# A written order of the threads' ticks in the two phases of a decoder step

## The diff under test

Two strings give the order of the ticks for phase 1 and phase 2, one letter for each tick: A is `ab`, C `ci`, S `scan`; a, b, c, o, n, x are `a2`, `b2`, `cp`, `out`, `n2`, `norm`. `places` turns a string into a list of places for each thread, and `merged` takes such a list where there is one. All engines use the same strings, in all steps; threads that a step lacks are left out of it, and threads that no string names (`am`, and `d`, the down projection beside phase 1 of step 8) stay evenly spread. POOL's order of the weights follows. Two waits are added, on ACT before GAM is taken from EX and on DVE before the convolution writes U.

```diff
-STEP2 = {"norm": (0.0, 0.5), "n2": (0.45, 1.0)}
+THREADS = {"A": "ab", "C": "ci", "S": "scan", "a": "a2", "b": "b2", "c": "cp", "o": "out", "n": "n2", "x": "norm"}
+PHASE1 = (
+    "AASCSCSACSSCSSCCSSCSSSSSSSSAASSASSSSSSSSSCSSSSSAASSAASSCSCSSCSSSSCACSSASSCSASASCSCC"
+)
+PHASE2 = (
+    "aboaoobaxbboaxbxoxbxabboxbnobbnbnxcbnobbocnxxboxnabocbobxnccocnobbbaabnnbaanb"
+)
+
+
+def places(order):
+
+    at = {}
+    for i, c in enumerate(order):
+        at.setdefault(THREADS[c], []).append((i + 0.5) / len(order))
+    return at
+
+
+STEP1, STEP2 = places(PHASE1), places(PHASE2)
...
-    at = {n: spans.get(n, (0.0, 1.0)) for n in names}
-    return [n for _, n in sorted(((at[n][0] + (k + 0.5) / TICKS[n] * (at[n][1] - at[n][0]), n) for n in names for k in range(TICKS[n])), key=lambda x: x[0])]
+    def place(n, k):
+        at = spans.get(n, (0.0, 1.0))
+        return at[k] if len(at) == TICKS[n] else at[0] + (k + 0.5) / TICKS[n] * (at[1] - at[0])
+    return [n for _, n in sorted(((place(n, k), n) for n in names for k in range(TICKS[n])), key=lambda x: x[0])]
...
-                order += projection_order(s, 0, ("ab", "ci"))
+                order += projection_order(s, 0, ("ab", "ci"), STEP1)
...
-                order += projection_order(l * NTB + NTB, q, ("d", "ab", "ci"))
+                order += projection_order(l * NTB + NTB, q, ("d", "ab", "ci"), STEP1)
...
-                    weave(ab=pe_ab(pe, s), ci=pe_ci(pe, s), scan=pe_scan(pe, s - 1))
+                    weave(STEP1, ab=pe_ab(pe, s), ci=pe_ci(pe, s), scan=pe_scan(pe, s - 1))
...
+        act.wait_ge(*c_act.of("ex", s))
         act.copy(flat(GAM).unsqueeze(2), EX[:, :, 64:65]).then_inc(*c_act.up("gam", s))
...
+        if s:
+            dve.wait_ge(*a_dve.of("y", s - 1))
         dve.wait_ge(*a_act.of("xa", s))
```

More of the change, by code:

```diff
@@ L953, in tensor_program @@
                 if s == 0:
-                    weave(ab=pe_ab(pe, s), ci=pe_ci(pe, s))
+                    weave(STEP1, ab=pe_ab(pe, s), ci=pe_ci(pe, s))
                 elif s == s0:
-                    weave(d=pe_d(pe, q0 - 1), ab=pe_ab(pe, s), ci=pe_ci(pe, s))
+                    weave(STEP1, d=pe_d(pe, q0 - 1), ab=pe_ab(pe, s), ci=pe_ci(pe, s))
                 else:
-                    weave(ab=pe_ab(pe, s), ci=pe_ci(pe, s), scan=pe_scan(pe, s - 1))
+                    weave(STEP1, ab=pe_ab(pe, s), ci=pe_ci(pe, s), scan=pe_scan(pe, s - 1))
                 if s == s0:
@@ L1400, in scalar_program @@
                 if s == 0:
-                    weave(ab=act_ab(act, s), ci=act_ci(act, s))
+                    weave(STEP1, ab=act_ab(act, s), ci=act_ci(act, s))
                 elif s == s0:
-                    weave(d=act_d(act, q0 - 1), ab=act_ab(act, s), ci=act_ci(act, s))
+                    weave(STEP1, d=act_d(act, q0 - 1), ab=act_ab(act, s), ci=act_ci(act, s))
                     act.wait_ge(*f_pe.of("d", q0 - 1, 7, 2))
                 else:
-                    weave(ab=act_ab(act, s), ci=act_ci(act, s), scan=act_scan(act, s - 1))
+                    weave(STEP1, ab=act_ab(act, s), ci=act_ci(act, s), scan=act_scan(act, s - 1))
                 if s == s0:
@@ L1897, in vector_program @@
                 if s == 0:
-                    weave(ab=dve_ab(dve, s), ci=dve_ci(dve, s))
+                    weave(STEP1, ab=dve_ab(dve, s), ci=dve_ci(dve, s))
                     dve_state(dve, l)
                 elif s == s0:
-                    weave(d=dve_d(dve, q0 - 1), ab=dve_ab(dve, s), ci=dve_ci(dve, s))
+                    weave(STEP1, d=dve_d(dve, q0 - 1), ab=dve_ab(dve, s), ci=dve_ci(dve, s))
                     dve_state(dve, l)
                 else:
-                    weave(ab=dve_ab(dve, s), ci=dve_ci(dve, s), scan=dve_scan(dve, s - 1))
+                    weave(STEP1, ab=dve_ab(dve, s), ci=dve_ci(dve, s), scan=dve_scan(dve, s - 1))
                 if s == s0:
```

## What the kernel has to compute

```python
for l in range(DEPTH):
    mod = (cs @ ada_w[l] + ada_b[l])[:, None, :]
    sh1, sc1, g1, sh2, sc2, g2 = jnp.split(mod, 6, axis=-1)
    h = rmsnorm(x, norm1_g[l]) * (1.0 + sc1) + sh1
    p = h @ w_in[l]                                   # 1024 -> 3456
    pa_x, pa_y, pb_q, pb_f, pb_v, pb_g, pc = jnp.split(p, offsets, axis=-1)
    ya = rglru_mixer(pa_x, pa_y, ...)                 # width 256, elementwise recurrence
    yb = hgrn2_mixer(pb_q, pb_f, pb_v, pb_g, ...)     # 6 heads of 64, chunks of 64 tokens
    yc = rwkv7_mixer(pc, ...)                         # 6 heads of 64, delta rule
    x = x + g1 * ((jnp.concatenate([ya, yb, yc], axis=-1) * mix_beta[l]) @ w_out[l])
    h = rmsnorm(x, norm2_g[l]) * (1.0 + sc2) + sh2
    x = x + g2 * swiglu(h, w_gate, w_up, w_down)      # 1024 -> 2816 -> 1024
return rmsnorm(x, final_g)
```

## The kernel as it stood

| | |
|---|---|
| median of 3 runs | 2840.22 us (2838.0 to 2846.15) |
| profiled execution | 2846.95 us |
| its span on the slowest core | 2845.3 us (cores 2812.7 to 2845.3) |
| PE busy | 2290.9 us, 81% |
| DVE busy | 1456.9 us, 51% |
| ACT busy | 1187.1 us, 42% |
| POOL busy | 483.8 us, 17% |
| mean granted TensorE clock | 0.918 |

### One profiled run, no edit

How to read it: one execution, slowest core, us unless ns; L and a number is a source line. 1 busy time by engine, 2 the same in 40 slices (tenths; PEclk the granted TensorE clock), 3 DMA queues, 4 the chain that set the end, 5 groups by cost and what they waited for, 6 DMA issues and landing times.

```text
span 2845.3 us, 57912 instructions; the slowest of 8 cores (2812.7 to 2845.3 us)
## 1 busy us (share of the span) xinstructions
PE 2290.9 (81%) x24096; PEld 1473.4 (52%) x24096; DVE 1456.9 (51%) x2866; ACT 1187.1 (42%) x2503; POOL 483.8 (17%) x912
## 2 busy tenths in 40 slices
PE   1666877877877799979996777787787769999998
PEld 0455665655655344534444666665665634454443
DVE  3287687687687332212115767666666732222222
ACT  1355566566565122112214646656656622222321
POOL 0410210210211122211231110110110112222200
PEclk9778988988988899989997988998898989999999
DMA  7964443543444677972584342342242356797521
GB/s 194 212 201 144 153 149 116 161 146 119 160 132 115 182 159 161 204 196 74 124 212 134 99 123 84 93 131 97 79 135 83 86 141 126 140 219 241 164 91 59
DMA packets 175284, 401.19 MB, mean 141 GB/s; under 512 B 18608, under 2 KB 79664, under 8 KB 175024
## 3 DMA queue, kind: packets, MB, share of 16 engines
q0 software_dynamic: 84960, 235.46, 33.1%
q1 hardware_dynamic: 88912, 157.83, 17.7%
q10 hardware_dynamic: 1152, 4.19, 0.4%
HBM read 355.47 MB, written 94.90 MB: 158 GB/s over the span
## 4 chain that ended last, share of the span: by engine, by line
PE 61%; DVE 15%; DMA 10%; ACT 10%; issue 2%; SPq 0%; POOL 0%; DVEq 0%; POOLq 0%; ACTq 0%
PE PS L69 61%; DVE BIG L84 7%; ACT BIG L72 6%; DMA wbf<-w_in_bf 3%; DVE BIG L90 3%; DMA w_in_bf<-wbf 3%; ACT BIG L75 2%; DVE BIG L93 2%; DMA BIG<-ada_w 2%; ACT HBF L72 1%; DVE XO L90 1%; DMA XN<-xend 1%; DMA XN<-h 1%; ACT L72 1%; DVE XN L84 1%
## 5 line engine op out<-in xcount | busy, mean ns | idle before, releaser
L69 PE MATMUL PS<-BIG,wbf 128*128 128x512 bf16 x3168 | 704.0, 381 | 21.2 <-DVE BIG L84 15.4
L69 PE MATMUL PS<-BIG 64*64 64x64 bf16 (+3 forms) x12256 | 403.0, 204 | 203.8 <-ACT BIG L75 126.0
L84 DVE TENSOR_TENSOR BIG<-BIG,PS 128x384 bf16<-128x384 bf16 (+2 forms) x400 | 241.2, 621 | 594.0 <-PE PS L69 516.9
L69 PEld LDWEIGHTS PS<-BIG,wbf 128*128 128x128 bf16 x3168 | 307.2, 98 | 388.2 <-DVE BIG L84 15.9
L69 PE MATMUL PS<-HBF,wbf 128*128 128x256 bf16 x3456 | 446.1, 286 | 64.3 <-DMA wbf<-w_in 33.8
L69 PEld LDWEIGHTS PS<-BIG 64*64 64x64 bf16 (+1 forms) x12256 | 295.0, 113 | 384.3 <-ACT BIG L75 155.4
L1978 POOL DMA_DIRECT2D wbf<-w_in_bf x378 | 202.9, 537 | 1255.7 <-PE PS L69 1170.3
L69 PEld LDWEIGHTS PS<-HBF,wbf 128*128 128x128 bf16 x3456 | 336.4, 102 | 139.4 <-DMA wbf<-w_in 42.7
L72 ACT ACTIVATE BIG<-PS 128x512 f32<-128x512 f32 (+1 forms) x304 | 162.2, 551 | 577.3 <-PE PS L69 577.2
L84 DVE TENSOR_TENSOR BIG<-BIG 128x192 f32<-128x192 f32 (+4 forms) x560 | 299.5, 566 | 48.1 <-ACT BIG L72 31.4
L75 ACT CAST BIG<-PS 128x384 bf16<-128x384 f32 (+2 forms) x448 | 186.3, 441 | 232.7 <-PE PS L69 227.4
(11 more groups left out here) (87 smaller groups left out, 2153.0 us busy)
## 6 DMA issues: line engine op xcount, KB each, us to landing
wbf<-w_in_bf POOLq DMA_DIRECT2D x378, 256.0 KB, 3.3
BIG<-ada_w SPq DMA_DIRECT2D x88, 512.0 KB, 4.5
xmid<-XO SPq DMA_DIRECT2D x16, 1024.0 KB, 5.0
wbf<-w_in POOLq DMA_DIRECT2D x54, 256.0 KB, 6.1
w_in_bf<-wbf POOLq DMA_DIRECT2D x54, 256.0 KB, 6.1
XN<-xend SPq DMA_DIRECT2D x12, 1024.0 KB, 7.1
wbf<-wg POOLq DMA_DIRECT2D x44, 256.0 KB, 4.8
wbf<-wu POOLq DMA_DIRECT2D x44, 256.0 KB, 5.6
```

What stands on the lines that cost most here:

```text
L69: return self.go(self.e.matmul(*a, **k))
L84: return self.go(self.e.tensor_tensor(*a))
```

## Timing with the edit

New time over old: 0.9595, so faster.

The changed kernel takes 2736.69 us (median of four executions, 2704.97 to 2789.39) beside 2840.14 for the kernel before. The ratio of the two is 0.9595 with a 95% interval of 0.9513 to 0.9678. About 103 us are gone between the medians, or 115 by the ratio, where 62.5 were forecast. Later sets gave ratios of 0.963 (0.9565 to 0.9696) and 0.9535 (0.949 to 0.9581). Ratios, and the last two columns of the table further down, leave out executions in which one die ran at a lower clock than the other, and where a kernel was profiled only in such an execution (phase 1's order alone), its phases are those of the four cores of the other die. The profiled execution is the 2704.97 one; its span is 2703.3 on the slowest core, 2674.8 on the fastest.

The account below looks back on a forecast made before the run. Hand-offs between engines were taken to bound the kernel. Layer 1's 42.5 us, steps 9 and 15's 6 and 5, layer 0's 11 and 1, less 3 for step 8, gave 62.5 us: 2778 us, range 2722 to 2850.

Parts of the forecast that it names:

- face-value rival: Hand walk without allowances: full clock in the rounds, nothing lost in phase 1; 102 us gained, 2738 us; chance 0.20.
- The end of phase 2: Layer 1, last HGRN2 output product to first projection: 13.87 us falls to 7.3, gain 6.6.
- The rounds: Layer 1, three rounds of the chunk loop, 18.15 us: loss of 1.7 to gain of 4.4, taken as 2.0.
- Up to the first output product: Layer 1, opening 17.55 us of phase 2: gain from -1.3 to 3, taken as 1.5.
- Layer 0: Phase 2 there keeps DVE's 47.34 us, BON on top; 2.2 us a step gained, 11 in five steps.
- head start: Layer 0: A0 comes some 3.7 us sooner because PE's first projections no longer stand behind DVE's last update.
- Phase 1: Projections bunched at the front, levels bare: loss of 1.4 us a layer-1 step (gain 0.15 to loss 3).
- wait for w_in_bf at the front: PE's wait for weights early in phase 1: 3.23 us falls to 1.1 (0 to 3.2); under 2 if right.
- Step 8: No output or second norm, so phase 2 gains 0; phase 1 with down projection from -12 to +5, taken as -3.
- no more than layer 0: ACT becomes the engine all chains wait on; 12 steps give 2.2 us each, total 23 us, 2817; chance 0.15.
- The clock falls in the bare levels: Phase 1 levels S8 to S27 at half clock: 4.4 us a step, 62 in 14 steps, 2840; chance 0.07.
- The starved front: C1 to C4 in phase 1 wait 8.8 us for six weight buffers instead of 1.1; 2885 us; chance 0.12.

Follow-up runs that it names:

- phase 1's order alone: Changed kernel with the written order kept for phase 1 only, phase 2 in the old spread; ratio 0.9942 to the kernel before.
- given alone: Old spreads of the kernel before, with only the output thread's 14 phase 2 places from the written order; 2772 to 2802 us, ratio 0.9777.
- filled kernel: Kernel before, with ten unread products put into PE's 4.19 us pause ahead of the first round's second product; ratio 0.9984.
- short products: Changed kernel with the adaLN products of steps 2 to 7 multiplying 64 of 1024 columns; 2680 to 2704 us.
- phase 2's order alone: Changed kernel with the written order kept for phase 2 only, phase 1 in the old even spread; 2738 and 2740 us, ratio 0.9629.
- a seventh buffer: Seven weight buffers instead of six: in the changed kernel ratio 0.9462, in the kernel before 0.9957.

## Review

### Why the forecast was right and where it was not

The direction was right, and so was the main place, phase 2; the size was not. The time lies where the face-value rival put it (2738), but not for that rival's reasons: it gave layer 1 12.5 and layer 0 3.7 a step, and with phase 1 counted a step gained 14.3 and 7.0. That the time fell within the stated range, 15 us above its low end, owes something to luck: the ratio of the last set, 0.9535, would put it at 2708, below the range.

*The end of phase 2* (6.6 forecast, 7.6 measured: 13.87 to 6.27) held, with 7.3 forecast for what remains. Of it 4.9 is the front of phase 1, the rest of 2.7 the order of phase 2, and there the earlier `out` ticks: given alone, they shorten this end by 3.0. Where the front is missing, PE waits first for S0's last key product, and not only for S1's update as written.

*The rounds* are the first mis-sized step: 2.0 taken, 5.4 measured (18.15 to 12.76), beyond even the upper bound of 4.4. I halved the gain of the full-clock walk because half clock stood in the rows, and so took the clock for a given where the new order removes the pause that lowers it. The filled kernel gives 1.5 of the 5.4 for that, at a clock that rose to 0.66 only in its second window. The other 3.9 I put down, by subtraction, to the order on ACT and DVE: in the filled kernel PE still waits 2.56 and 1.05 in the rounds, in the changed one no more than 0.37. No run gives this part by itself. The Trainium skill ("TensorE: Matmul & The Clock Gate", section "HAM oscillation — how this bites in real kernels") says that waits of TensorE between its blocks of work make the clock fall again and again. The filled pause agrees (0.50 to 1.00), and its price here was 1.5 us of 49.

*Up to the first output product*: 1.5 taken, 2.4 measured (17.55 to 15.13). The gate product and the first norm did move ahead, and ACT and DVE filled up.

*Layer 0* is the second mis-sized step, and here the reasoning failed: "DVE's 47.34 us stay, with BON on top". The cut is on PE, and DVE's work has no need to end there. Its last updates and products run beside the first projections (phase 1 holds 37.98 us of DVE work, 33.69 before). The head start was put at 3.7 a step; phase 2 lost 9.0, of which 5.0 is the front and 4.0 phase 2's own order. The short products show that DVE bounds the stretch; that its load is fixed per cut does not follow.

*Phase 1* came at a loss of 0.6 in layer 1 and 2.0 in layer 0 (1.4 to 1.5 taken). The wait for w_in_bf at the front, 1.1 taken, is 2.78 in the step shown (0.44, 0.99 and 1.35), over the 2 us set as its test. Over all 14 steps and 8 cores of the profile it is 2.6 in the mean and over 2 us in 83 of 112 cases (1.4 and 42 of 112 before); I had counted on its falling. From the first projection to the first square it takes 20.6 us (12.9 before), the levels 14.5 (21.1), the rest 21.2 (20.9), in the mean of the same 112: what the levels lose, the front holds, as forecast.

The bare levels did not all keep the full clock. In the step shown it is 1.00, but in 20 of the 112 the mean clock of the levels is below 0.90, which was the sign named for that rival; before, none is below 0.92. Step 3 of layer 0 on the same core:

```profile
395.55 1.92 PE L69 MATMUL PS<-HBF,wbf 128*128 128x256 bf16 x16
...
401.38 1.60 PE L69 MATMUL PS<-BIG 64*64 64x64 bf16 x60 [0.47 <-DVE BIG L81]
403.18 0.85 PE L69 MATMUL PS<-BIG 64*64 64x64 bf16 x24 [0.20 <-ACT BIG L75]
404.21 0.85 PE L69 MATMUL PS<-BIG 64*64 64x64 bf16 x24 [0.18 <-DVE BIG L84]
405.00 3.15 PE L69 MATMUL PS<-HBF,wbf 128*128 128x256 bf16 x16
```

```profile
404.20:407.50 3.30, 3.29 (x36) 2.52 (x37) 3.04 (x7) 1.17 (x3) 0.08 (x1) 0.50 0.02 5
```

PE stands still for 0.47 us at the longest in the rows ahead of the fall, so waits far under 4 us did not keep the clock up, as I had assumed. The sixteen products at 405.00 then take 3.15 us, where those at 395.55 took 1.92. The 20 slow cases take 16.0 us for the levels, the others 14.1.

*Step 8*: a loss of 3 forecast, a gain of 6.7 measured; 4.2 of it come with phase 2's order alone. I had counted its phase 2 at nothing because `out` and `n2` are absent.

From the two profiles, middle core each: six phases 2 of 9.0 and six of 14.9 give 143, step 8 6.7, start, FFN and end 12, less 18 in phase 1; 144 us, beside 142 between the two spans. Most other executions of the changed kernel are longer (middle cores up to 2724), which is why the timed gain is smaller.

The rivals: "no more than layer 0" fell, since ACT did become full (95%) but only at 34 us. PE's one long wait in phase 2 is for ACT (3.33 us, ahead of the variance product). "The clock falls in the bare levels" came true in a fifth of the steps and at a small price: 1.9 us in each of these, 0.3 a step in the mean, where 4.4 was priced. The starved front fell as priced (8.8 us a step; 2.6 came), though weights are now what PE waits for longest in phase 1 (2.6 of 6.6 us of waits). What makes one core up to 44 us later than the middle one in some executions (up to 34 in the kernel before) stays open: a seventh buffer shortened the waits and left that.

### What to carry to other kernels

When three engines take turns, look for the chain whose results the others wait for (here `out`), and place its ticks so that its results are ready before the next block of TensorE work asks for them; taking this one chain's places away cost the whole gain. Cut stretches at one engine's events, but let the other engines' work cross the cut before calling it fixed. Put work whose inputs are ready ahead of the first wait of the next phase: the front of phase 1 was worth 5.0 us a step.

### What the runs showed that was not expected

Filling PE's pause with idle products restored the clock (0.50 to 1.00 and 0.66 in the two windows) and moved the time by nothing that can be told. Most of what the faster products gained went into longer waits: 0.94 and 0.51 us of waits turned into 2.56 and 1.05. And in the changed kernel the clock fell to 0.50 within the levels of step 3, though PE's longest wait ahead of the fall was 0.47 us.
